# Leaving out VectorE's and ScalarE's waits for the operation in front, at some hundred sites of a two-model kernel

**Trace summary.** One profiled execution on the slowest core, in us unless ns is written; L12 is line 12 of the kernel. 1 busy time (PEld: TensorE's weight loads), 2 busy tenths in 40 slices (PEclk: granted clock), 3 DMA queues, 4 the chain that ended last, 5 costly groups with the idle time before them and its releaser, 6 DMA issues.

```text
span 1456.4 us, 20346 instructions
## 1 busy us (share of the span) xinstructions
PE 1344.4 (92%) x7872; PEld 1181.7 (81%) x7872; DVE 1067.7 (73%) x1502; ACT 717.8 (49%) x955; POOL 0.4 (0%) x5
## 2 busy tenths in 40 slices
PE   6979799999999997899997899998699999999996
PEld 6778699998777775899996688997687887878884
DVE  5766687786787887777876757867466869688685
ACT  3432445553565555454453643433145756566563
POOL 0000000000000000000000000000000000000000
PEclk9969899999999998999998899999799999999999
DMA  8628687875677774667563342320064978878772
GB/s 339 252 88 329 206 322 245 306 249 200 221 276 254 268 260 164 258 212 260 198 210 100 118 165 86 103 80 19 1 237 166 376 247 300 284 252 332 242 266 100
DMA packets 84352, 312.92 MB, mean 215 GB/s; under 512 B 9504, under 2 KB 9728, under 8 KB 83520
## 3 DMA queue, kind: packets, MB, share of 16 engines
q1 hardware_dynamic: 82080, 298.88, 58.3%
q10 hardware_dynamic: 2176, 12.74, 2.6%
HBM read 310.54 MB, written 1.05 MB: 214 GB/s over the span
## 4 chain that ended last, share of the span: by engine, by line
PE 79%; DVE 12%; ACT 4%; DMA 3%; issue 2%; DVEq 0%; ACTq 0%; SPq 0%
PE ps L439 78%; DVE w_low L398 3%; DMA ring<-stream 2%; DVE junk L398 1%; ACT w_high L398 1%; DVE rs L398 1%; DVE t_one L398 1%; PE ps L1036 1%; DVE t_two L398 1%; DVE y_experts L398 1%; DVE all L398 1%; DMA ring<-moe 0%; DVE sc L398 0%; DVE sm L398 0%; ACT t_two L398 0%
## 5 line engine op out<-in xcount | busy, mean ns | idle before, releaser
L398 DVE TENSOR_TENSOR w_low<-ring,w_high 128x1024 fp32r<-128x1024 f32 x368 | 441.1, 1222 | 148.8 <-ACT w_high L398 145.6
L398 ACT ACTIVATE w_high<-ring 128x1024 fp32r<-128x1024 f32 x368 | 385.5, 1057 | 286.5 <-PE ps L439 194.3
L439 PE MATMUL ps<-x_high,w_high 128*128 128x256 f32 (+1 forms) x784 | 235.2, 300 | 28.3 <-DVE x_low L398 21.7
L439 PE MATMUL ps<-x_low,w_high 128*128 128x256 f32 (+1 forms) x784 | 232.5, 297 | 0.0
L439 PE MATMUL ps<-x_high,w_low 128*128 128x256 f32 (+1 forms) x784 | 232.2, 296 | 0.0
L439 PEld LDWEIGHTS ps<-x_high,w_high 128*128 128x128 f32 x784 | 154.0, 196 | 37.3 <-issue 13.7
L439 PEld LDWEIGHTS ps<-x_low,w_high 128*128 128x128 f32 x784 | 154.2, 197 | 2.5
L439 PEld LDWEIGHTS ps<-x_high,w_low 128*128 128x128 f32 x784 | 153.9, 196 | 2.8
L439 PE MATMUL ps<-h_high,w_high 128*128 128x256 f32 x512 | 145.5, 284 | 2.5 <-DVE h_low L398 1.5
L439 PE MATMUL ps<-h_low,w_high 128*128 128x256 f32 x512 | 144.9, 283 | 0.0
L439 PE MATMUL ps<-h_high,w_low 128*128 128x256 f32 x512 | 144.9, 283 | 0.0
(11 more groups left out here) (304 smaller groups left out, 2079.6 us busy)
## 6 DMA issues: line engine op xcount, KB each, us to landing
ring<-stream SPq DMA_DIRECT2D x376, 512.0 KB, 4.8
ring<-moe SPq DMA_DIRECT2D x192, 512.0 KB, 4.9
tab_two<-tab ACTq DMA_DIRECT2D x1, 2824.0 KB, 16.6
gw<-gw ACTq DMA_DIRECT2D x1, 2304.0 KB, 15.5
cond<-cvec ACTq DMA_DIRECT2D x2, 512.0 KB, 5.5
x<-xT ACTq DMA_DIRECT2D x1, 1024.0 KB, 11.7
ctx_first<-ctxT ACTq DMA_DIRECT2D x1, 1024.0 KB, 5.4
ctx<-ctxT ACTq DMA_DIRECT2D x1, 1024.0 KB, 6.8
```

Source lines behind the costliest of these rows:

```text
L398: return op(*a, **k).then_inc(self.sem, 1)
L439: return pe.matmul(out, stationary, moving, start=start, stop=stop, skip_group_check=True)
```

**Timings so far.**

- three runs: 1457.34 us median (1454.37 to 1459.2)
- profiled execution: 1457.7 us in all, span 1456.4 us
- mean granted clock of TensorE: 0.957
- TensorE busy: 1344.4 us (92%), 7872 matmuls
- VectorE busy: 1067.7 us (73%), 1502 instructions
- ScalarE busy: 717.8 us (49%), 955 instructions
- moved from and to memory: 312.92 MB in 84352 packets, 215 GB/s in the mean
- chain that ended last: PE 79%, DVE 12%, ACT 4%, DMA 3%, issue 2%

**Task.**

```python
for i in range(2):                                  # first block
    shift, scale, gate = ada_modulation(c, ada_w[i, 0], ada_b[i, 0])   # silu(c) @ w + b
    h = x * (1 + scale) + shift
    y = windowed_gqa(h, ...) if i == 0 else recurrent_block(h, ...)
    x = layer_norm(ALPHA * x + (1 + gate) * y, ln_g[i, 0], ln_b[i, 0])
    shift, scale, gate = ada_modulation(c, ada_w[i, 1], ada_b[i, 1])
    y = square(relu((x * (1 + scale) + shift) @ w1[i])) @ w2[i]
    x = layer_norm(ALPHA * x + (1 + gate) * y, ln_g[i, 1], ln_b[i, 1])
x = x + grid_sincos(256)                            # second block
ctx = modulate(rmsnorm(ctx, n1g), shift_ctx, scale_ctx)   # a context of 256 tokens
h = modulate(rmsnorm(x, n1g), shift1, scale1)
y = [hyena, hgrn (gated linear recurrence), fourier](h @ w_in) @ w_out
x = x + gate1 * y
h = modulate(rmsnorm(x, n2g), shift2, scale2)
x = x + gate2 * moe(h)                              # 16 experts in 4 groups, top 2
out = rmsnorm(x, fin_g)
```

**Patch.** The buffers `junk` become pairs, and every second dot product takes the second one and leaves out the wait for the one in front. At the sites below `apart` is set where two neighbours touch different data (or the same data is only read), in part from the second of a loop on. A new mode, `apart="two"`, waits for the operation two in front; layer norm 3 uses it: its two operations for a tile k stood next to each other and are now separated by the first one of tile k + 1. The diff, cut to its core:

```diff
-        self.junk = view("junk", aT2, 1024)
-        self.junk_mlp = view("junk", aB + 4096, 1024)
-        self.junk_rnn = view("junk_rnn", aXL, 1024)
-        self.junk_first = view("junk", aT1, 1024)
+        twice = lambda *at: tuple(view("junk", a, 1024) for a in at)
+        self.junk, self.junk_in = twice(aT2, aT2 + 1024), twice(aT2)
+        self.junk_mlp, self.junk_mlp2 = twice(aB + 4096, aB + 9216), twice(aB + 4096, aB + 5120)
+        self.junk_rnn, self.junk_first = twice(aXL, aXL + 1024), twice(aT1, aT1 + 1024)
...
-        if self.sem is not None and not apart:
+        if apart == "two":
+            self.engine.wait_ge(*self.last_but_one)
+        elif self.sem is not None and not apart:
             self.engine.wait_ge(self.sem, self.counts[self.sem])
+        if self.sem is not None:
+            self.last_but_one = (self.sem, self.counts[self.sem])
...
     def modulated(n, s_=0):
-            A(m.XH[...], m.T2[...], ACT.Copy, s.x_high)
+            A(m.XH[...], m.T2[...], ACT.Copy, s.x_high, apart=True)
...
-        A(m.Vv[:, b, :], PS[:, b, :], ACT.Copy, s.v_val)
+        A(m.Vv[:, b, :], PS[:, b, :], ACT.Copy, s.v_val, apart=True)
...
     def modulation(junk, conds=((0, 0),), only=range(2), last=True):
-                op(vv.tensor_tensor_reduce, junk, m.piece(c), m.COND[v], ...)
+                second = len(junk) == 2 and dotted[0] % 2 == 1
+                dotted[0] += 1
+                op(vv.tensor_tensor_reduce, junk[second], m.piece(c), m.COND[v], ..., apart=second)
...
     def normalized(n, src, scale, shift):
-                op(..., m.T2[:, k, :], src[:, k, :], scale[:, k:k + 1], m.RSTD, ALU.mult, ALU.mult, inc=s.t2 if k % 2 else None)
+                op(..., m.T2[:, k, :], src[:, k, :], scale[:, k:k + 1], m.RSTD, ALU.mult, ALU.mult, inc=s.t2 if k % 2 else None, apart=k > 0)
...
-                   inc=s.x_low if k % 2 else None)
+                   inc=s.x_low if k % 2 else None, apart=True)
...
-        for k in range(KT):
-            op(vv.scalar_tensor_tensor, m.T1[:, k, :], m.T1[:, k, :], ga[:, k:k + 1], m.RSTD, ALU.mult, ALU.mult)
-            op(vv.scalar_tensor_tensor, m.X[:, k, :], m.T1[:, k, :], ba[:, k:k + 1], m.POS[:, k, :], ALU.add, ALU.add, inc=s.x_pos if k % 2 else None)
+        for k in range(KT + 1):
+            if k < KT:
+                op(vv.scalar_tensor_tensor, m.T1[:, k, :], m.T1[:, k, :], ga[:, k:k + 1], m.RSTD, ALU.mult, ALU.mult, apart=k > 0)
+            if k > 0:
+                n = k - 1
+                op(vv.scalar_tensor_tensor, m.X[:, n, :], m.T1[:, n, :], ba[:, n:n + 1], m.POS[:, n, :], ALU.add, ALU.add, inc=s.x_pos if n % 2 else None,
+                   apart="two")
...
-                op(vv.tensor_tensor_scan, m.RF[:, n, ::-1], f[:, n, ::-1], m.ZERO, 1.0, ALU.mult, ALU.add)
+                op(vv.tensor_tensor_scan, m.RF[:, n, ::-1], f[:, n, ::-1], m.ZERO, 1.0, ALU.mult, ALU.add, apart=n > 0)
...
     def sums(p):
-            op(vv.tensor_tensor, m.YE[:, 0, :], m.YE[:, 0, :], PS[:, 6:8, :]..., ALU.add, inc=s.y_add)
+            op(vv.tensor_tensor, m.YE[:, 0, :], m.YE[:, 0, :], PS[:, 6:8, :]..., ALU.add, inc=s.y_add, apart=True)
...
     for k in range(KT):
-        op(vv.tensor_scalar, m.X[:, k, :], m.T1[:, k, :], m.par("fing", k), None, ALU.mult, inc=s.final)
+        op(vv.tensor_scalar, m.X[:, k, :], m.T1[:, k, :], m.par("fing", k), None, ALU.mult, inc=s.final, apart=k > 0)
```

More of the change, by code:

```diff
@@ L1126, in modulated @@
             act.wait_ge(s.t2, 4 * n + p + 1)
-            A(m.XH[:, s_, 2 * p:2 * p + 2, :], m.T2[:, 2 * p:2 * p + 2, :], ACT.Copy, s.x_high)
+            A(m.XH[:, s_, 2 * p:2 * p + 2, :], m.T2[:, 2 * p:2 * p + 2, :], ACT.Copy, s.x_high, apart=True)
     def first_x(p):
@@ L1534, in modulation @@
                 col = ADA_COL[ada[0]] + off + j
-                op(vv.tensor_tensor_reduce, junk, m.piece(c), m.COND[v], 1.0, 0.0, ALU.mult, ALU.add, m.MOD[:, col:col + 1],
-                   inc=s.ada if n == len(conds) - 1 else None)
+                second = len(junk) == 2 and dotted[0] % 2 == 1
+                dotted[0] += 1
+                op(vv.tensor_tensor_reduce, junk[second], m.piece(c), m.COND[v], 1.0, 0.0, ALU.mult, ALU.add, m.MOD[:, col:col + 1],
+                   inc=s.ada if n == len(conds) - 1 else None, apart=second)
         if last:
@@ L1546, in modulated @@
             for k in (2 * p, 2 * p + 1):
-                op(vv.tensor_scalar, m.T2[:, k, :], src[:, k, :], scale[:, k:k + 1], shift[:, k:k + 1], ALU.mult, ALU.add, inc=s.t2 if k % 2 else None)
+                op(vv.tensor_scalar, m.T2[:, k, :], src[:, k, :], scale[:, k:k + 1], shift[:, k:k + 1], ALU.mult, ALU.add, inc=s.t2 if k % 2 else None, apart=k > 0)
         return lambda: [low_part(n, p, s_) for p in range(4)]
@@ L1552, in low_part @@
         k = slice(2 * p, 2 * p + 2)
-        op(vv.tensor_tensor, m.XL[:, s_, k, :], m.T2[:, k, :], m.XH[:, s_, k, :].bitcast(F32), ALU.subtract, inc=s.x_low)
+        op(vv.tensor_tensor, m.XL[:, s_, k, :], m.T2[:, k, :], m.XH[:, s_, k, :].bitcast(F32), ALU.subtract, inc=s.x_low, apart=True)
     def normalized(n, src, scale, shift):
@@ L1770, in mlp @@
             chunks = len(A2_TURNS[t - 8]) if t >= 8 else 2
+            junk = m.junk_mlp2 if t >= 8 else m.junk_mlp
             low_upto(w + 5)
@@ L1967, in short_conv @@
         for n in (2 * part, 2 * part + 1):
-            op(vv.tensor_scalar, m.U[:, n, :], m.ZP[:, n, 0:256], m.par("hycw", n), m.par("hycb", n), ALU.mult, ALU.add)
+            op(vv.tensor_scalar, m.U[:, n, :], m.ZP[:, n, 0:256], m.par("hycw", n), m.par("hycb", n), ALU.mult, ALU.add, apart=True)
             for j in (1, 2):
@@ L1999, in output_low @@
         vv.wait_ge(s.mix_high, count)
-        op(vv.scalar_tensor_tensor, m.MXS[1][:, k, :], src, gain, m.MXS[0][:, k, :].bitcast(F32), ALU.mult, ALU.subtract, inc=s.mix_low)
+        op(vv.scalar_tensor_tensor, m.MXS[1][:, k, :], src, gain, m.MXS[0][:, k, :].bitcast(F32), ALU.mult, ALU.subtract, inc=s.mix_low, apart=True)
     vv.wait_ge(s.kf_mm, 4)
@@ L2049, in vector_program @@
     op(vv.tensor_tensor, right, right, total[:, 0, :, 0:1].broadcast_to([P, 4, P]), ALU.mult)
[L2050 removed]
+    op(vv.tensor_tensor, left, left, total[:, 1, :, 1:2].broadcast_to([P, 4, P]), ALU.mult, inc=s.out_q, apart=True)
     gate(1)
@@ L2062, in vector_program @@
         op(vv.tensor_tensor, m.ODIAG.rearrange("p (n t) -> p n t", n=8)[:, 4 * half:4 * half + 4, :], m.ident.unsqueeze(1).broadcast_to([P, 4, P]),
-           m.ORT[:, 4 * half:4 * half + 4].unsqueeze(2).broadcast_to([P, 4, P]), ALU.mult, inc=s.o_diag)
+           m.ORT[:, 4 * half:4 * half + 4].unsqueeze(2).broadcast_to([P, 4, P]), ALU.mult, inc=s.o_diag, apart=half > 0)
     for n in range(2):
@@ L2191, in sums @@
             vv.wait_ge(s.y_out, 2)
-            op(vv.tensor_tensor, m.YE[:, 0, :], m.YE[:, 0, :], PS[:, 6:8, :].rearrange("p c n -> p (c n)"), ALU.add, inc=s.y_add)
+            op(vv.tensor_tensor, m.YE[:, 0, :], m.YE[:, 0, :], PS[:, 6:8, :].rearrange("p c n -> p (c n)"), ALU.add, inc=s.y_add, apart=True)
             for c in range(2):
                 half = m.YE[:, 1, c * 512:(c + 1) * 512]
-                op(vv.tensor_tensor, half, half, PS[:, 1 + 2 * c, :], ALU.add, inc=s.y_add if c else None)
+                op(vv.tensor_tensor, half, half, PS[:, 1 + 2 * c, :], ALU.add, inc=s.y_add if c else None, apart=True)
     def results(i, r):
```

143 lines of the change are left out of this document (72 added, 71 removed).

**Predicted.** TensorE was taken to bound the kernel, working 1344.4 of 1456.4 us, so only waits in front of its pauses count. Eleven terms summed to 9.98 us, say 10.0, off the 1457.34 median: 1447.4 stated, range 1443.4 to 1451.8.

**Outcome.** Change in run time: -0.67%.

The changed kernel takes 1446.3 us (median of 6 runs, 1445.56 to 1450.52) against 1457.18 for the kernel before in the same job (6 runs, 1454.37 to 1459.2): 10.9 us less, a ratio of 0.9933 with a 95% interval of 0.9915 to 0.995. The forecast was 1447.4, in a range of 1443.4 to 1451.8. The profiled execution took 1446.31 us in all, its span 1444.9, 11.5 less than the span before.

The account below looks back on a forecast made before the run.

Parts of the forecast that it names:

- the cover: Most of some hundred sites lie under busy TensorE or a copy waiting for it; priced at nothing, uncovered 0.12 us each.
- only what falls in those can be won: At most 112 us of the span lie outside matmuls; the change can win only what falls there.
- step 7: Last layer norm taken apart: 1.8 us less for VectorE, 1.0 us (0.6 to 1.85) less in the end.
- double wait: Two dot products waiting for each other and for their chunk; removal worth up to 0.25 us, taken as 0.23.
- Rival (c): The pause between operations comes without the wait too; time unchanged at 1457.3 us, chance 0.03.
- the start: One x_low and the pair T2 and x_high before TensorE's start at 44.41: 0.43 us (0.25 to 0.5).
- the end: Last eight multiplications lose 0.84 us on VectorE, output transfers follow each other: 0.40 us (0.2 to 0.84) gained.
- the heads of step 8: Heads in the second block's mixers: 0.10 us of that part's 2.60 (1.6 to 3.3).
- The clock: TensorE's lower clock after pauses may be spared or moved; one short stretch allowed either way, 1.7 us.
- Rival (d): Slower: the lower clock falls over dense TensorE work; five new stretches of 3.4 us give 1464.3, chance 0.03.
- Rival (a): Larger gain: two short low-clock stretches less and the norm taken apart gives its full 1.85: 1443.1 us, chance 0.09.
- Rival (b): Only part comes through: at half of the places something else is late next; 5.0 us left, 1452.3, chance 0.13.

Follow-up runs that it names:

- splits_ordered: The changed kernel with all 368 splits of weights (w_low) waiting again for the VectorE operation in front: 1453.5 us, ratio 0.9966 to the kernel before.
- the second profile: Profile of the changed kernel run once more, unaltered: 1445.98 us, span 1445.4, ratio 0.9899 to the kernel before.
- dots_only: The kernel before with only the paired junk buffers for the dot products: 1456.16 us, ratio 0.9984, by itself not to be told from no change.
- norm_only: The kernel before with only the last layer norm's two operations taken apart: ratio 0.999, not to be told from no change.
- warm_before: The kernel before, all its waits in place, with warm's products of ones by ones in TensorE's pauses: 1444.43 us, ratio 0.9914.
- fused_end: The changed kernel with eight operations for nine in the last norm and four output transfers for two: 1448.73 us, ratio 0.9899 to the kernel before.
- warm_more: warm with more such products, also in the attention, and the router's ten small products spread: 1427.15 us, ratio 0.9788 to the kernel before.
- warm: fused_end with products of ones by ones, never read, in TensorE's longest pauses: 1435.52 us, ratio 0.9837 to the kernel before.

**Why the prediction was right, and where it was not.**

**The bound and the cover were right for the waits.** Nearly all that they gave lies in pauses of TensorE, and comes from what stands in front of them. For the time as a whole "only what falls in those can be won" was too strict: 3.3 of the 11.5 us came out of TensorE's busy time, 1.32 of it in step 7. splits_ordered shows it from the other side: 368 waits more cost 6 to 7.5 us, not 44, of which the pauses in front of which they stand give 2, and nothing once the first MLP runs.

**The prices were right.** 0.12 for a 128x256 operation (measured 0.126 in the norm), 0.13 a copy (0.14), up to 0.23 for a double wait. Rival (c) is not what this kernel shows: it would have left 1457.3 and starts of 0.52, and the starts became 0.395. So the sentence of the Trainium skill that the prediction names ("VectorE: DVE Perf Modes", § The DRAIN you can't avoid) does not hold for these operations. The same section also says that a next operation that is not held starts earlier, and with this the rows agree; the prediction left that out. Whether its eight copies were held by something else no run here shows.

**The sum was right, 9.98 against 9.78, or 10.44 with step 7 as the whole change has it.** Eight of eleven terms came within 0.1. The misses: the start, 0.43 against 0.22, below its lower bound of 0.25, and not settled, as the second profile would give 0.71 (2.60 to 1.89); the end, 0.40 against 0.62, where the eight operations gave 0.88 and the last transfer took 0.26 of it back; the heads of step 8, 0.10 against nothing. Step 7 has no single value. I took "1.0 (0.6 to 1.85)". By itself the norm gives 0.66: TensorE at the lower clock is nearly as slow as VectorE was, and little of VectorE's 1.9 us is seen behind it. In the whole change it gives 1.32, where the low stretch ends sooner; dots_only shows that the sooner end without the change in the norm gives nothing.

**The clock was named and underpriced as a spread.** I allowed 1.7 us either way. Between the first profiles of the two kernels it moved in at least six places: 1.69 less behind the recurrence, 1.30 less at the last norm's mean (6.66 to 5.35 us for the same products), sooner full speed in step 7 (counted there), 1.02 less in the attention (not separated from the changed sites there); 1.23 more in the start, 1.47 more in front of the experts. That is 4.0 gained and 2.7 lost, 1.3 net, and two pauses at 1305 to 1308 of the changed kernel's first profile, 0.8 together, where its second one has a single one of 0.35, took 0.8 back. With 10.44 for the waits (step 7 at 1.32) this makes 10.9 of the 11.5 between the spans; the rest is not assigned. That the forecast hit to 1.1 us is in part luck, because these terms nearly cancelled. The sum of waits it stands on is nevertheless confirmed, pause by pause, in two profiles, but for the start.

**Rival (d), the clock falling over dense work,** exists. It is what happens at 1057.03: the lower level over 3.4 us of products, 1.4 to 1.5 us lost. That and the later start are two such places, not five, so they did not decide. Rival (a), gains from the low stretches, exists as well: 1.69 at the recurrence and 1.30 at the last norm's mean. Rival (b), other covers next, applies to the start, the heads and, in norm_only, step 7.

What stays open: the start. In the changed kernel's first profile TensorE reached full clock 2.2 us later than in the kernel before, in its second one it did not. Over the eleven profiles without added products it gets there at 23.9 to 26.3 us, with the change and without it, so it is not the change's doing; what sets it was not found.

**What to carry to other kernels.**

Price a wait from two groups of the same operation in the trace, one ordered and one not, then count only those in a chain that ends a pause of the bounding engine; such a sum was good to half a microsecond in 10 here, though single terms of it were off by a third to a half. Look at the granted clock behind every pause before you call the remaining idle time harmless: with the waits gone, TensorE was idle for 104 us and busy at half clock for 85, and products that nobody reads, put in its pauses, gave about as much as all the waits (warm_before 0.9914). From fused_end's 0.9899 to warm_more's 0.9788 they gave, with the small products of the router spread, another 16 us on top of them.

**What the runs showed of the hardware that was not expected.**

- The same products can take 1.69 to 3.22 us longer behind a pause. At the recurrence's last pair the stretch behind the pause takes 10.60 us after pauses up to 1.37 us and 12.29 or more after those from 1.64 up, in fourteen profiles. The pause there is itself longer where the products in front ran at full clock, so which of the two decides is open.
- TensorE need not be idle for its clock to fall. Behind a 2.3 us piece of products of four columns, without any pause, it ran at 1.2 GHz for 3.4 us, in four of the six profiles of kernels that have the whole change and this piece in its place, and in one of the six of other kernels; in the two with the piece spread it did not. What decides is open.
- The granted clock has no record in the first 24 us of the kernel before and the first 26 of the changed one (15 to 26 over all fourteen profiles), and the views print full speed there. The count of products tells it. The same stretch of before and after, in the stretches view:

```profile
24.00:26.20 2.20, 2.20 (x20) 2.20 (x20) 1.99 (x5) 0.00 (x0) 0.00 (x0) 1.00 1.03 410
```

```profile
24.00:26.20 2.20, 2.20 (x12) 2.20 (x12) 1.99 (x4) 0.00 (x0) 0.00 (x0) 1.00 1.02 408
```

Both read 1.00 and 2.20 us busy, with 20 products in one and 12 in the other. The 8 products are about 1 us, and the changed kernel is that much behind at 45 us.
- Products of ones by ones, at 0.12 us a row (4.18 us for 36 rows), kept the clock up in the norms of warm and warm_more that had them (warm_before has one low stretch there, at 790.8), but not in the attention of warm_more. The kernels had 176 to 257 of them. In warm's norms the real products behind them still started when VectorE's or ScalarE's tile was there, 0.6 to 1.2 us after the last of them; in warm_more's attention four groups start right behind them, without a pause.
